# A convolution's closing product moved from VectorE to GpSimd as two operations, one matmul cut to 16 columns, and the order of all engines drawn anew

### What does this kernel compute?

```python
def causal_conv(u, hist, w):                     # u: 3 * 512 channels; CONV_W = 4
    T = u.shape[1]
    up = jnp.concatenate([hist.astype(u.dtype), u], axis=1)
    y = up[:, 0:T] * w[0]
    for j in range(1, CONV_W):
        y = y + up[:, j:j + T] * w[j]
    return jax.nn.silu(y), up[:, -(CONV_W - 1):]
...
def pool_layer(h, norm_g, w_in, w_grp, scale, w_out, hist, pos0):
    z = rms_norm(h, norm_g) @ w_in
    u, gate = z[..., :C_WIDTH], z[..., C_WIDTH:]
    ...
        means.append((hi[..., cols] - lo) / cnt[None, :, None])     # trailing mean over w positions
    pooled = jnp.concatenate(means, axis=-1) - u.astype(f32)
    mixed = jnp.einsum('btgc,gcd->btgd', pooled..., w_grp.astype(f32))
    ...
    y = h + (mixed * jax.nn.silu(gate)) @ w_out
```

### What was edited?

The closing operation of the 54 pairs moves from VectorE's program to GpSimd's. There it is two operations, thp * yv written back over thp, and thp + yv into the output, with a wait of the second for the first. The semaphore counts two for each pair, and every waiter counts in twos. The matmul of the tile before in step EP, for tiles 2 to 16, takes 16 columns of its band matrix rather than 128. The order tables of all engines are drawn anew, with the PSUM bank of each step; the steps are the same but for CB, which left ORDER_DVE and stands in ORDER_POOL.

```diff
@@ step EP, TensorE
                         e.matmul(out, lhsT=cu[:, cc], rhs=bcur[:, ch // 2, :], start=True, stop=False)
-                        i = e.matmul(out, lhsT=pr[:, cc], rhs=bprev[:, ch // 2, :], start=False, stop=True)
+                        i = e.matmul(bank[b][:, c * NT:c * NT + 16], lhsT=pr[:, cc], rhs=bprev[:, ch // 2, 0:16], start=False, stop=True)
@@ steps CA and CB, ScalarE
-                    on.wait_ge(dve_silu, k // 2 - 1)
+                    on.wait_ge(pool_silu, 2 * (k // 2) - 2)
...
-                    on.wait_ge(dve_silu, n - 1)
+                    on.wait_ge(pool_silu, 2 * n - 2)
@@ out of dve_program
-            def CB(u, c, p):
-                k = n_cv(u, c, 2 * p) - 1; W = span(u)
-                if p == 0 and u > 1 and n_raw(u, c) > 1:
-                    on.wait_ge(st_raw[n_raw(u, c) % 2], 16 * (n_raw(u, c) // 2))
-                on.wait_ge(act_th, n_pair(u, c, p))
-                e.scalar_tensor_tensor(out=conv_out(u, c)[:, 2 * p:2 * p + 2, 0:W], in0=pair_of(thp[:], W), scalar=1.0, in1=pair_of(yv2(k), W), op0=ALU.add, op1=ALU.mult).then_inc(dve_silu)
@@ into pool_program
+            def CB(u, c, p):
+                k = n_cv(u, c, 2 * p) - 1; W = span(u)
+                if p == 0 and u > 1 and n_raw(u, c) > 1:
+                    on.wait_ge(st_raw[n_raw(u, c) % 2], 16 * (n_raw(u, c) // 2))
+                on.wait_ge(act_th, n_pair(u, c, p))
+                e.tensor_tensor(out=pair_of(thp[:], W), in0=pair_of(thp[:], W), in1=pair_of(yv2(k), W), op=ALU.mult).then_inc(pool_silu)
+                on.wait_ge(pool_silu, 2 * n_pair(u, c, p) - 1)
+                e.tensor_tensor(out=conv_out(u, c)[:, 2 * p:2 * p + 2, 0:W], in0=pair_of(thp[:], W), in1=pair_of(yv2(k), W), op=ALU.add).then_inc(pool_silu)
@@ ORDER_POOL, a stretch of it before and after (all five tables are replaced)
-SK.3 KD.1.0 KD.1.1 ON.0.0 SA.1.0 NA.8 PK.6 DY2.2 DG.2.0 DY3.2 SA.1.1 DK.2.0 DK.2.1 L1.2 NA.9 KD.2.0 NA.10 PK.7 ON.1.0 WO ON.1.1
+DY2.2 DY3.2 DG.2.0 CB.3.2.0 NA.9 DK.2.0 HA.5 DK.2.1 L1.2 CB.3.2.1 PK.7 WO ON.1.0 CB.4.0.0 CB.4.0.1 CB.4.1.0 NA.10 KD.2.0 CB.4.1.1
```

More of the change, by code:

```diff
@@ L54 @@
[L54 to L61, removed]
@@ new lines @@
+PK.1:0 PC.1.1.0:3 PC.1.1.1:6 PK.2:1 AT.0:4 PC.1.1.2:5 PC.1.1.3:0 PC.0.2.0:4 DT.0.0:7 AS.0.0.0:3 AS.0.0.1:6 AS.0.0.2:7 AS.0.0.3:3
+PC.1.2.0:6 DY2.0:5 AS.0.0.4:0 AS.0.1.0:7 AS.0.1.1:4 AS.0.1.2:3 AV.0.0:0 PC.1.2.1:5 AS.0.1.3:7 PC.1.2.2:4 AT.1:0 PC.1.2.3:3 NB.3:2
+DG.0.0:1 G.0.0:7 AS.0.1.4:1 G.0.1:1 G.1.0:6 AV.0.1:5 NB.4:2 PQ.3:4 DV.0:0 AS.1.0.0:3 PK.3:7 AS.1.1.0:1 DK.0.0:52 PC.2.0.0:3
+PC.2.0.1:0 PC.2.0.2:5 AT.2:1 L1.0:2 AV.1.0:6 LR.0.2:2 PC.2.0.3:1 PQ.4:3 LX.0.2:06 PK.4:2 PC.2.1.0:0 AC.0:6 LR.0.4:4 PC.2.1.1:7
@@ new lines @@
+LX.0.4:51 AS.2.0.0:4 LR.0.8:5 DT.1.0:1 LX.0.8:35 AV.1.1:4 DW.0.0:5 DT.1.1:4 PC.2.1.2:1 PC.2.1.3:6 AS.2.0.1:0 AV.2.0:7 PC.2.2.0:4
+G.2.0:0 G.1.1:7 PC.2.2.1:1 DY2.1:6 SW:32 G.2.1:5 AS.2.1.0:3 AT.3:2 AS.2.1.1:6 PC.2.2.2:0 DV.1:3 NB.5:7 DG.1.0:2 SK.0:4 AS.3.0.0:6
+DG.1.1:1 DK.1.0:64 DK.1.1:27 PC.2.2.3:3 SK.1:1 AS.3.0.1:6 AS.3.1.0:4 AS.3.1.1:2 PQ.5:7 PK.5:6 NB.6:4 AV.2.1:1 L1.1:0 AT.4:3 SK.2:2
+LR.1.2:4 PQ.6:0 AC.1:1 AV.3.0:3 LX.1.2:24 AC.2:5 LR.1.4:2 PC.3.0.0:4 AS.4.0.0:3 LX.1.4:15 AS.4.0.1:2 SK.3:7 LR.1.8:6 PC.3.0.1:1
@@ new lines @@
+PC.3.0.2:5 LX.1.8:37 PC.3.0.3:2 LR.1.16:6 SO:3 PK.6:7 LX.1.16:41 PC.3.1.0:6 PC.3.1.1:4 LR.1.32:1 G.3.0:3 LX.1.32:52 PC.3.1.2:1
+AV.3.1:5 PC.3.1.3:6 AV.4.0:4 LC1.1:2 PC.3.2.0:5 G.4.0:2 LC2.1:1 DT.2.0:6 DW.1.0:4 DW.1.1:1 PC.3.2.1:3 DT.2.1:0 G.3.1:7 SA.1.0:64
+AS.4.1.0:1 AS.4.1.1:2 SB.1.0:05 AT.5:6 AC.3:3 PC.3.2.2:1 AV.4.1:2 NB.7:4 G.4.1:6 NB.8:0 AS.5.0.0:5 DY2.2:7 AS.5.0.1:2 AS.5.1.0:3
+DG.2.0:4 PC.3.2.3:7 AS.5.1.1:5 PQ.7:0 AT.6:4 SA.1.1:23 DG.2.1:5 DK.2.0:17 PC.4.0.0:6 DK.2.1:23 PC.4.0.1:5 SB.1.1:17 AS.6.0.0:2
@@ new lines @@
+AV.5.0:4 L1.2:3 G.5.0:1 LR.2.2:7 PK.7:2 AS.6.0.1:4 AS.6.1.0:3 AS.6.1.1:6 AV.5.1:5 LX.2.2:74 DV.2:3 LR.2.4:7 AC.4:5 PC.4.0.2:4
+PC.4.0.3:6 PC.4.1.0:7 LX.2.4:02 PC.4.1.1:5 PC.4.1.2:3 G.6.0:0 LR.2.8:2 AT.7:4 PC.4.1.3:6 LX.2.8:27 PQ.8:5 PK.8:4 AC.5:2 LR.2.16:7
+PC.4.2.0:3 AV.6.0:6 OC.0.0:1 LX.2.16:72 PC.4.2.1:0 G.5.1:7 LR.2.32:6 PC.4.2.2:2 PC.4.2.3:1 AS.7.0.0:6 NB.9:3 G.6.1:0 LX.2.32:62
+NB.10:1 AV.6.1:5 LC1.2:6 G.7.0:4 DT.3.0:2 LC2.2:3 OC.1.0:6 PC.5.0.0:1 DW.2.0:5 DW.2.1:3 PC.5.0.1:7 AS.7.0.1:0 DT.3.1:6 PC.5.0.2:2
@@ new lines @@
+PC.5.0.3:0 SA.2.0:53 PQ.9:1 SB.2.0:75 AS.7.1.0:2 AS.7.1.1:0 PK.9:6 AC.6:3 PC.5.1.0:7 PC.5.1.1:2 PC.5.1.2:5 AT.8:0 O.0.0:3 G.8.0:7
+DY2.3:2 PC.5.1.3:0 DG.3.0:3 PQ.10:1 G.7.1:6 AV.7.0:2 DG.3.1:3 PC.5.2.0:5 DK.3.0:04 AS.8.0.0:7 DK.3.1:32 AS.8.0.1:0 AS.8.1.0:4
+AV.7.1:7 AS.8.1.1:3 L1.3:0 DV.3:2 AV.8.0:4 AT.9:7 LR.3.2:0 PC.5.2.1:3 SA.2.1:20 LX.3.2:76 AS.9.0.0:2 AS.9.0.1:4 SB.2.1:70 LR.3.4:6
+G.8.1:2 LX.3.4:74 AS.9.1.0:0 NB.11:6 AS.9.1.1:7 LR.3.8:5 AV.8.1:4 PC.5.2.2:3 AC.7:0 PC.5.2.3:6 NB.12:5 LX.3.8:74 PK.10:0 LR.3.16:7
@@ new lines @@
+G.9.0:4 LX.3.16:57 AC.8:3 LR.3.32:6 AV.9.0:5 PC.6.0.0:7 PC.6.0.1:6 LX.3.32:31 PC.6.0.2:0 LC1.3:5 PC.6.0.3:3 LC2.3:2 PQ.11:1
+DT.4.0:5 DW.3.0:7 DW.3.1:2 PC.6.1.0:6 PC.6.1.1:4 AV.9.1:0 AT.10:5 DT.4.1:3 G.10.0:7 G.9.1:2 PK.11:0 PC.6.1.2:3 PC.6.1.3:5 G.10.1:6
+AS.10.0.0:4 AS.10.0.1:7 PC.6.2.0:2 NB.13:3 AS.10.1.0:5 NB.14:4 DY2.4:1 AV.10.0:7 PC.6.2.1:0 AS.10.1.1:5 PQ.12:3 AT.11:1 DG.4.0:5
+PC.6.2.2:4 PC.6.2.3:7 PK.12:5 G.11.0:1 AC.9:2 PQ.13:0 DG.4.1:2 AS.11.0.0:4 AV.10.1:7 PC.7.0.0:6 PC.7.0.1:2 AS.11.0.1:4 AS.11.1.0:7
@@ new lines @@
+AS.11.1.1:3 AT.12:5 PK.13:4 DK.4.0:76 DK.4.1:25 PC.7.0.2:7 AV.11.0:3 AS.12.0.0:6 AS.12.0.1:2 L1.4:5 AS.12.1.0:1 PC.7.0.3:6
+LR.4.2:2 AC.10:5 O.0.1:1 AV.11.1:3 PQ.14:2 LX.4.2:53 PC.7.1.0:1 LR.4.4:5 PC.7.1.1:7 PC.7.1.2:3 LX.4.4:65 PC.7.1.3:0 AC.11:4
+AS.12.1.1:6 LR.4.8:5 PK.14:1 PC.7.2.0:7 PC.7.2.1:5 DV.4:4 LX.4.8:63 G.12.0:0 AT.13:6 PC.7.2.2:3 PC.7.2.3:4 AV.12.0:7 G.11.1:6
+G.12.1:5 NB.15:0 AS.13.0.0:7 NB.16:3 AS.13.0.1:4 AS.13.1.0:7 AS.13.1.1:0 LR.4.16:4 AV.12.1:3 PC.8.0.0:7 PC.8.0.1:4 PC.8.0.2:0
@@ new lines @@
+PQ.15:6 PC.8.0.3:2 OC.1.1:1 LX.4.16:74 PK.15:3 O.1.0:1 PQ.16:7 SA.3.0:40 AV.13.0:2 LR.4.32:1 O.1.1:6 AC.12:4 O.2.0:3 SB.3.0:01
+PC.8.1.0:5 PK.16:4 OC.2.0:0 PC.8.1.1:1 SA.3.1:26 G.13.0:3 PC.8.1.2:6 AT.14:2 G.14.0:0 PC.8.1.3:5 AV.13.1:2 AS.14.0.0:1 G.13.1:7
+PC.8.2.0:4 PC.8.2.1:1 G.14.1:2 G.15.0:3 AS.14.0.1:6 AS.14.1.0:5 AC.13:4 LX.4.32:10 PC.8.2.2:6 AT.15:4 LC1.4:7 PC.8.2.3:1 O.2.1:2
+AS.14.1.1:0 SB.3.1:37 G.16.0:5 AS.15.0.0:2 AS.15.0.1:3 AV.14.0:7 AS.15.1.0:4 AS.15.1.1:0 AV.14.1:2 OC.2.1:6 AT.16:1 LC2.4:3
@@ new lines @@
+O.3.0:4 DT.5.0:7 AS.16.0.0:0 AV.15.0:2 AV.15.1:6 DW.4.0:1 DW.4.1:3 AS.16.0.1:4 AS.16.1.0:0 G.15.1:2 DT.5.1:7 AV.16.0:6 AC.14:4
+O.3.1:0 SA.4.0:67 OC.3.0:1 G.16.1:4 SB.4.0:75 DY2.5:0 O.4.0:6 DG.5.0:3 O.4.1:0 DG.5.1:7 DK.5.0:53 DK.5.1:16 O.5.0:0 SA.4.1:75
+AS.16.1.1:3 OC.3.1:1 L1.5:6 DV.5:2 E2.0:3 LR.5.2:5 O.5.1:7 LX.5.2:62 EU.0.0:5 LR.5.4:3 EG.0.0:6 EU.0.1:4 E2.1:2 LX.5.4:30 EG.0.1:1
+SB.4.1:32 LR.5.8:0 EU.1.0:5 EP.0.0:4 EP.0.1:0 LX.5.8:32 O.6.0:6 OC.4.0:1 LR.5.16:4 EM.0.0:3 AV.16.1:2 EU.1.1:0 EM.0.1:5 LX.5.16:14
@@ new lines @@
+E2.2:2 EP.1.0:3 LR.5.32:0 EO.0.0:1 LX.5.32:54 EO.0.1:7 LC1.5:0 EG.1.0:1 LC2.5:5 OC.4.1:6 DT.6.0:4 DT.6.1:2 EU.2.0:7 DW.5.0:0
+DW.5.1:5 EG.1.1:3 O.6.1:4 EG.2.0:2 EP.1.1:1 O.7.0:3 EG.2.1:0 DY2.6:5 SA.5.0:21 EM.1.0:7 EM.1.1:4 O.7.1:2 EU.2.1:5 EP.2.0:7
+DG.6.0:1 E2.3:4 EO.1.0:3 SB.5.0:27 DG.6.1:6 EO.1.1:4 DK.6.0:12 DK.6.1:76 EU.3.0:3 EG.3.0:4 L1.6:5 EM.2.0:1 AC.15:2 EP.2.1:0
+LR.6.2:7 O.8.0:6 LX.6.2:50 EM.2.1:7 EG.3.1:1 LR.6.4:2 EO.2.0:5 EO.2.1:0 LX.6.4:73 EU.3.1:6 E2.4:2 LR.6.8:5 SA.5.1:07 AC.16:4
@@ new lines @@
+EP.3.0:3 LX.6.8:65 EP.3.1:0 SB.5.1:73 OC.5.0:6 LR.6.16:2 EU.4.0:5 EU.4.1:2 LX.6.16:67 DV.6:3 O.8.1:4 LR.6.32:0 E2.5:6 EG.4.0:7
+EG.4.1:5 EM.3.0:2 LX.6.32:61 EM.3.1:3 O.9.0:0 EU.5.0:6 LC1.6:2 EO.3.0:1 LC2.6:3 EO.3.1:4 DW.6.0:2 DT.7.0:1 DW.6.1:3 EG.5.0:7
+OC.5.1:5 DT.7.1:4 EP.4.0:1 O.9.1:2 SA.6.0:35 EU.5.1:4 O.10.0:6 SB.6.0:70 O.10.1:1 DY2.7:3 EP.4.1:5 EM.4.0:2 EP.5.0:7 DG.7.0:0
+E2.6:5 EG.5.1:3 EM.4.1:4 EU.6.0:0 DG.7.1:5 DK.7.0:24 EO.4.0:3 EG.6.0:0 DK.7.1:75 EO.4.1:2 L1.7:4 EP.5.1:7 SA.6.1:56 EM.5.0:3
@@ new lines @@
+LR.7.2:4 EG.6.1:2 EM.5.1:5 LX.7.2:76 EU.6.1:3 OC.6.0:4 SB.6.1:75 EP.6.0:6 LR.7.4:0 EO.5.0:1 LX.7.4:47 DV.7:5 O.11.0:0 E2.7:1
+LR.7.8:4 EO.5.1:7 O.11.1:6 LX.7.8:05 EU.7.0:4 LR.7.16:1 EG.7.0:3 EP.6.1:7 LX.7.16:06 EU.7.1:5 LR.7.32:1 OC.6.1:0 EG.7.1:6
+LX.7.32:14 EM.6.0:2 EM.6.1:0 LC1.7:3 O.12.0:7 LC2.7:1 E2.8:4 DT.8.0:2 DW.7.0:3 DT.8.1:0 DW.7.1:1 O.12.1:5 EO.6.0:4 EO.6.1:2
+EP.7.0:7 EU.8.0:0 EP.7.1:4 EG.8.0:2 SA.7.0:35 DY2.8:7 EU.8.1:4 EM.7.0:3 EM.7.1:0 EG.8.1:1 SB.7.0:75 EP.8.0:6 EP.8.1:3 EO.7.0:4
@@ new lines @@
+DG.8.0:0 EO.7.1:7 E2.9:6 SA.7.1:53 DK.8.0:02 EM.8.0:4 EM.8.1:7 EU.9.0:5 DG.8.1:6 EG.9.0:4 DK.8.1:15 EU.9.1:7 SB.7.1:36 EO.8.0:0
+EO.8.1:2 L1.8:1 E2.10:5 EG.9.1:3 EP.9.0:6 EU.10.0:5 OC.7.0:6 LR.8.2:4 EU.10.1:7 LX.8.2:10 EM.9.0:2 O.13.0:4 OC.7.1:6 EP.9.1:1
+LR.8.4:0 EG.10.0:2 LX.8.4:56 O.13.1:1 EM.9.1:0 LR.8.8:5 EG.10.1:6 LX.8.8:75 EP.10.0:3 EP.10.1:0 EO.9.0:7 E2.11:4 LR.8.16:5
```

(45 more changed lines are left out.)

234 lines of the change are left out of this document (73 added, 161 removed).

### What does the profiler show before the change?

One profiled execution on the slowest core, in us unless ns is written; L12 is line 12 of the kernel. 1 busy time (PEld: TensorE's weight loads), 2 busy tenths in 40 slices (PEclk: granted clock), 3 DMA queues, 4 the chain that ended last, 5 costly groups with the idle time before them and its releaser, 6 DMA issues.

```text
span 784.8 us, 24088 instructions; the slowest of 8 cores (769.5 to 784.8 us)
## 1 busy us (share of the span) xinstructions
PE 683.8 (87%) x8527; PEld 491.9 (63%) x8611; DVE 557.7 (71%) x1282; ACT 476.8 (61%) x929; POOL 229.4 (29%) x290
## 2 busy tenths in 40 slices
PE   0668878898899999899997898998999989998986
PEld 0447565576687677667775566666666657674654
DVE  0386895899999998999895863854684665464334
ACT  2356864588878978674677656355746575462240
POOL 6132233722513431721320620430250053020100
PEclk9988988999999999999999999999999999999899
...
GB/s 183 189 172 122 28 26 146 29 155 52 116 180 3 176 56 56 49 110 82 169 151 154 192 191 125 56 129 151 127 127 137 75 116 97 129 76 175 42 43 81
DMA packets 40251, 87.73 MB, mean 112 GB/s; under 512 B 7551, under 2 KB 12927, under 8 KB 38470
## 3 DMA queue, kind: packets, MB, share of 16 engines
...
...
## 4 chain that ended last, share of the span: by engine, by line
PE 47%; DMA 22%; issue 10%; DVE 10%; ACT 7%; SPq 1%; POOL 1%; DVEq 0%; ACTq 0%; POOLq 0%
PE psb L633 13%; PE psb L628 9%; DMA hd<-t_hx 8%; PE psb L658 7%; DMA yp<-t_EA 4%; PE psb L981 3%; DMA rd<-t_EA 3%; DMA t_EA<-hd 3%; DMA t_Wab<-wab 2%; DVE t_EA L1367 2%; PE psb L845 2%; PE psb L830 1%; PE psb L1046 1%; DMA t_hx<-xp 1%; PE psb L716 1%
## 5 line engine op out<-in xcount | busy, mean ns | idle before, releaser
L1367 DVE SCALAR_TENSOR_TENSOR t_EA<-psb,t_par,t_EA 128x256 f32<-128x256 f32 x288 | 119.7, 474 | 3.3 <-ACT t_EA L1117 3.1
L658 PE MATMUL psb<-t_EA,t_Wab 128*128 128x259 bf16 x768 | 101.7, 281 | 4.9 <-DVE t_R L1530 0.7
L658 PEld LDWEIGHTS psb<-t_EA,t_Wab 128*128 128x128 bf16 x768 | 73.2, 100 | 23.5 <-issue 10.0
L633 PE MATMUL psb<-t_Wab,t_EA 128*128 128x512 bf16 (+3 forms) x392 | 81.8, 353 | 4.5 <-DMA t_Wab<-wab 2.0
L628 PE MATMUL psb<-t_EA,t_Wab 128*128 128x128 bf16 (+1 forms) x1088 | 66.4, 219 | 1.5 <-ACT t_EA L1165 0.6
L628 PE MATMUL psb<-t_xb,t_Wab 128*128 128x128 bf16 (+1 forms) x1088 | 65.8, 220 | 0.0
L628 PEld LDWEIGHTS psb<-t_EA,t_Wab 128*128 128x128 bf16 x1088 | 62.2, 98 | 4.4 <-issue 3.0
L628 PEld LDWEIGHTS psb<-t_xb,t_Wab 128*128 128x128 bf16 x1088 | 62.0, 99 | 1.9
L633 PE MATMUL psb<-t_Wab,t_xb 128*128 128x512 bf16 (+1 forms) x255 | 61.2, 383 | 1.8 <-issue 1.1
L633 PEld LDWEIGHTS psb<-t_Wab,t_EA 128*128 128x128 bf16 (+1 forms) x408 | 39.1, 101 | 36.0 <-issue 7.9
L1165 ACT ACTIVATE t_EA<-psb,t_negM 128x512 bf16<-128x512 f32 (+2 forms) x72 | 45.5, 659 | 18.5 <-PE psb L716 16.1
...
## 6 DMA issues: line engine op xcount, KB each, us to landing
...
```

The costliest lines, as they stand in the source:

```text
L633: i = e.matmul(bank[b][0:NT, 0:n], lhsT=xT[:, k, 0:NT], rhs=W[:, k, 0:n], start=(k == 0), stop=(k == 7))
L658: i = e.matmul(bank[b][:, 0:259], lhsT=WC(c)[:, j, k, :], rhs=XT[u % 2][:, k, :], start=(k == 0), stop=(k == 7))
L1367: e.scalar_tensor_tensor(out=yv[k % 4], in0=bank[bk][:, r:r + 256], scalar=w, in1=yv[k % 4], op0=ALU.mult, op1=ALU.add).then_inc(dve_tap)
```

### What were the times without the change?

| | |
|---|---|
| time, median of 3 runs | 786.86 us (784.66 to 787.73) |
| profiled execution | 786.43 us; span of its slowest core 784.8 us (cores: 769.5 to 784.8) |
| TensorE (PE) busy | 683.8 us (87% of the span) |
| VectorE (DVE) busy | 557.7 us (71%) |
| ScalarE (ACT) busy | 476.8 us (61%) |
| GpSimd (POOL) busy | 229.4 us (29%) |

### Did it help?

Faster: a run takes 1.1% less time than it did.

The changed kernel takes 777.87 us (median of 4 runs, 775.08 to 781.72) against 787.05 us before (784.66 to 787.73). The ratio is 0.9888, with a 95% interval of 0.9852 to 0.9924: 9 us faster. The profiled execution took 777.75 us; its slowest core spans 776.2 us.

A forecast was written before the change was run, and what follows sets the result against it. Between 200 and 400 us TensorE and VectorE were taken to share the limit, and after 480 us TensorE to lead. The sum was 786.9 - 5 - 2 - 1 = 779 us, with a range of 765 to 794 us.

The forecast's parts named there:

- Relief of VectorE: Over the 350 us of convolution: VectorE saves 39 us, mostly off the path; 5 us of it expected back.
- The shortened matmul: After 480 us, where TensorE leads: 112 columns fewer in 120 matmuls save at most 6 us, counted as 2 us.
- The order tables: New order tables: can move the time either way, counted as a gain of 1 us.
- The way to the slower side: A pair behind GpSimd's wait ahead of L1717 holds the tanh buffer and ScalarE: about 795 us; chance of slower 0.21.
- The sizes of the moved work: Closing operations: 39 us off VectorE, some 100 us onto GpSimd, its load rising from about a third to about 60%.

### Why the predicted time was right, and its terms were not

The main cause: the change is 9 us faster because VectorE is rid of 54 closing products in the convolution stretch, in which it shares the limit with TensorE. With VectorE given 54 operations of 674 ns again, and nothing else changed, the kernel took 1.0034 of the time before instead of 0.9888: the relief is worth 11.5 us, about 4 either way as an estimate from the two intervals. It pays only together with the new order, in which less waits for GpSimd. The new order with the product on VectorE took 1.0092 of the time before, the old order with the product on GpSimd 1.0451; each half alone loses.

**Relief of VectorE, said to be worth 5 us.** The mechanism was right, the size was not: giving the time back cost 11.5 us, putting the product itself back 16 us. TensorE was busy for 93.6 and 93.1 us of two stretches of 100 us before, so it was said to have only about 6.5 us of each 100 left to win. Over 350 us of convolution that is 23 us, and the prediction counted 5 of them without a row for that share. This is the step that failed: the relief gave about half of the idle share, and not a fifth. That idle share was not exceeded, so these runs do not show that TensorE was further from its limit than its busy share said. The number of matmuls suggests it (1476 and 1190 in the same windows in place of 1400 and 1118, 5 to 6% more), but their columns rose by 3.2% in the mean of the 8 cores, and TensorE's busy time by 2.4%. Nor is all that was won in these windows the relief: from the end of the convolution's unit 2 to that of unit 6 (units of 256 frames) the kernel before took 186.5 us, the changed one 173.7, and the changed one with VectorE's time put back 181.2. What the relief did there shows in TensorE's waits for VectorE between 100 and 420 us, a mean of the 8 cores: 11.0 us before, 5.9 in the changed kernel, 14.1 with the time put back. The Trainium skill, page "Perfetto Trace Analysis", section "Identifying the Most-Contended Engine", warns that the busy share of matmuls is no good measure of how near a kernel is to its limit, as they are pipelined, and names the matmul work done and the share of the weight loads instead. The trace agrees in kind, and the difference is small: between 200 and 400 us the busy time of the matmuls rose by 2.4%, their columns by 3.2%, the busy time of the weight loads by 5.2% (143.2 to 150.6 us, mean of the 8 cores).

**The shortened matmul, said to be worth 2 us.** It is worth nothing that can be measured: the changed kernel with 128 columns stood at 0.9883, with 16 at 0.9888; the kernel before with 16 columns stood at 0.9988 (0.9947 to 1.0029). The 2 us can neither be shown nor ruled out, as each interval leaves room for about 4. Each of the 120 matmuls still has its weight load of 96 ns, the likely reason, which no run tested by itself; the line in the trace of the changed kernel:

```profile
L1025 PEld LDWEIGHTS psb<-t_EA x120: 95/96/98, 469.3 to 759.8; 128*128 128x128 bf16 x120
```

**The order tables, counted as a gain of 1 us.** This step failed most. The tables are no term of their own: new tables with the product on VectorE took 1.0092, some 7 us more than before, old tables with it on GpSimd 1.0451, both together 0.9888. The tables were drawn for the move, and it needs them. The mixed kernels, and the one with the time put back, have the 54 steps inserted by hand into a table drawn without them, so they show what these placements cost, not the best that either order could do.

**The way to the slower side: a pair stands behind GpSimd's wait for VectorE's sums, holds the only tanh buffer and ScalarE with it, about 795 us.** The danger was real, and in the old order it cost more than that: 1.0451 of the time before, of which 3.9 points left when the close was one operation of two. The path was another one. The tanh waited for its buffer about as long in the old order as in the new, 5.2 and 4.8 us between 100 and 420 us. What grew were the waits for work behind a pair: VectorE's normalised queries waited 12.5 us for roots from GpSimd in the old order, 0.9 us in the changed kernel, and all waits for GpSimd were 46.3 us against 20.1 (mean of the 8 cores; 3.8 before the change). GpSimd's own waiting does not tell the two orders apart. Here is the group of its roots, before and in the changed kernel (columns: busy us, mean ns, idle time before and what ended it):

```profile
L1717 POOL TENSOR_TENSOR t_r<-t_r,t_half 128x10 f32<-128x10 f32 x16 | 32.3, 2021 | 58.2 <-DVE t_r L1383 58.0 <-POOL t_Xt L1789 0.2
```

```profile
L1719 POOL TENSOR_TENSOR t_r<-t_r,t_half 128x10 f32<-128x10 f32 x16 | 31.7, 1981 | 7.6 <-DVE t_r L1376 7.6
```

And with the product moved but the old order kept, the wait ahead of the roots and those who waited for them (us, times):

```profile
  DVE t_r L1376: 10.2, 3
...
  DVE t_qnb L1383: 19.8, 11
```

GpSimd stood 58 us ahead of the roots before, 7.6 us in the new order and 10.2 us in the old one: pairs filled that wait in either. The new order is better because others wait less for what stands behind a pair.

**The sizes of the moved work.** The product was said to free 39 us of VectorE and to add 100 us to GpSimd. Its operations took 38.1 us in the mean of the eight cores, but VectorE's busy time fell by 24.6 us in that mean (557.0 to 532.4; by 25.4 us on the slowest cores). The other 13.5 us came back as longer operations of VectorE beside a busier GpSimd: with the new order and the product on VectorE its busy time was 558.9 us, so the order does not lengthen them. GpSimd gained 122.3 us, and its load between 200 and 400 us, said to rise to about 60%, was 72.9% and 67.3%: one operation took 1271 ns, while the row that the estimate used, with one broadcast input, took 1040 ns. Neither was a term of the sum.

So the forecast time (779 us, measured 778) came out of a sum whose terms were 5, 2 and 1 us, where the runs show one gain of 11 to 16 us from the relief, set against what the new order costs elsewhere: with the product on VectorE it stood 0.9% above the kernel before. That the two meet within 1 us is luck. Part of what the new order costs is the start, where the last tap of the convolution's first unit ends 7 us late; over the first 100 us TensorE was also granted less clock, 0.83 to 0.90 on the 8 cores where it was 0.93 to 0.95 before, and no run parts the two. Another part is a hole just before 440 us, when the residual's load lands late; TensorE has 10.4 us of idle time there, in the trace of the changed kernel:

```profile
438.72 0.69 DVE L1600 TENSOR_TENSOR t_hx<-psb,t_hx 128x512 f32<-128x512 f32 x1 [10.63 <-DMA t_hx<-xp]
...
439.67 1.87 PE L981 MATMUL psb<-t_Woab,t_catA 128*128 128x512 bf16 x4 [10.37 <-DVE t_hx L1600]
```

The hole belongs to the new order: 6 of the 8 cores of the changed kernel have this wait, of 9.0 to 10.8 us, and so have 7 of 8 with the new order and the product on VectorE (8.7 to 10.9 us). In the kernel before no wait of TensorE from 395 to 505 us is over 4.1 us.
